# One layer of a diffusion backbone on 8 cores: the FFN's shift and scale computed on DVE, prelude and end of pooling in another order

### What does this kernel compute?

```python
def modulation(cond, w_mod, b_mod):
    m = jax.nn.silu(cond) @ w_mod + b_mod          # (1024,) @ (1024, 6144)
    return jnp.split(m[..., None, :], 6, axis=-1)

sh1_x, sc1_x, ga1_x, sh2_x, sc2_x, ga2_x = modulation(c, w_mod[i], b_mod[i])
sh1_c, sc1_c, ... = modulation(c_ctx, w_mod[i], b_mod[i])
hc = rmsnorm(ctx, g_pre_mix[i]) * (1.0 + sc1_c) + sh1_c
hx = rmsnorm(x, g_pre_mix[i]) * (1.0 + sc1_x) + sh1_x      # x: 2048 x 1024, ctx: 256 x 1024
# mixer: u_pool, u_lru, u_gate, g_pool, g_lru = split(h @ w_in)
#   y_pool: 2D window means (2, 4, 8, 16) minus identity, then a 256x256 matmul per group
#   y_lru:  4-tap conv, gates, scans in both directions, times gelu(u_gate); 8 blocks of 128 channels
mix_x = (sigmoid(g_pool) * (y_pool @ w_proj_pool) + sigmoid(g_lru) * (y_lru @ w_proj_lru)) @ w_out
x = x + ga1_x * rmsnorm(mix_x, g_post_mix[i])
fx = conv_ffn(rmsnorm(x, g_pre_ffn[i]) * (1.0 + sc2_x) + sh2_x, rows, GRID_W, p)
x = x + ga2_x * rmsnorm(fx, g_post_ffn[i])
```

### What was edited?

The FFN's shift and scale (modulation channels 3072 to 5119) leave the pooling stage. DVE multiplies transposed weight tiles with `silu(c)`, spread over the partitions, and sums along the row, in recurrent blocks 0 to 5; two buffers of 512 KB take the 16 tiles. The mixer's gate stays on TensorE (`mods(4)`, `mods(5)`); its gain is turned and stored in block 7 and not in block 2. `zg` of the pooling's seventh block and `zu(1)` change places with later work, and in the prelude `ident` is loaded ahead of the weights, and tile group 0 is read out of PSUM ahead of group 1's norm. The FFN's gate is computed as before, on TensorE in the FFN.

```diff
 # PE
-            e.wait_ge(*d_ident[0])
             cols = hold(s_der["bc"], 6)
             for q in R4:
...
+                if q == 1:
+                    e.wait_ge(*d_ident[0])
...
             pool_mix(3)
-            mods(6)
             project_pool("u", 4, R4)
-            mod_columns(6)
             project_pool("zg", 4, R4)
-            mods(7)
             project_pool("u", 5, R4)
-            mod_columns(7)
             pool_mix(2)
             project_pool("zg", 5, R4)
-            mods(8)
             project_pool("u", 6, R4)
-            mod_columns(8)
-            project_pool("zg", 6, R4)
-            mods(9)
+            project_pool("zg", 7, R4)
             project_pool("u", 7, R4)
-            mod_columns(9)
             pool_mix(1)
-            project_pool("zg", 7, R4)
...
             zu(0)
             conv(0)
-            zu(1)
+            project_pool("zg", 6, R4)
             for n in N8:
...
                 merge1p(n, 0)
+                if n == 0:
+                    zu(1)
                 gates(n, 1, 0)
...
-                if n == 2:
+                if n == 7:
                     e.wait_ge(*s_der["GG1"])
                     turn_gain(0, GG1, 6)
 # ACT
+            e.wait_ge(*d_crow[0])
+            e.activation(out=sx, in_=sx, func=AF.Silu).then_inc(*s_silu.tick(1))
...
             row_in(3)
+            hidden1(0)
             normed(1)
-            hidden1(0)
             normed(2)
 # DVE
+            hidden1(0)
             normed(1)
-            hidden1(0)
+            hidden1(1)
             normed(2)
-            hidden1(1)
+            hidden1(2)
             normed(3)
-            hidden1(2)
             hidden1(3)
...
+            def modulate(n, j):
+                if j < len(COND[n]):
+                    i = COND[n][j]
+                    e.wait_ge(*d_wm2[i % 2][i])
+                    e.scalar_tensor_tensor(out=wm2[i % 2], in0=wm2[i % 2], scalar=1.0, in1=sx, op0=ALU.mult, op1=ALU.mult,
+                                           accum_out=modx[:, i:i + 1]).then_inc(*s_cond.tick(i))
...
                 pregate(n, 1)
+                modulate(n, 0)
                 sums(n, 2)
-                if n == 1:
-                    e.wait_ge(*s_modA[9])
+                if n == 6:
+                    e.wait_ge(*s_cond.last)
+                    e.wait_ge(*s_modA[5])
...
+                modulate(n, 1)
                 if n < 7:
                     cast_in(n + 1)
                 if n < 6:
                     diag(e, n + 2)
+                modulate(n, 2)
                 scaled_in(n, 0)
 # with
+        COND = [[24, 25, 26], [27, 28, 29], [30, 31, 32], [33, 34, 35], [36, 37], [38, 39], [], []]
 # SP
+            e.dma_start(out=ident, in_=ident_d[:, :]).then_inc(*d_ident.tick(0))
             e.dma_start(out=vecs, in_=vecs_d[:, :]).then_inc(*d_vecs.tick(0))
-            for i in range(4):
+            for i in N8:
                 load_wm(i)
-            e.dma_start(out=ident, in_=ident_d[:, :]).then_inc(*d_ident.tick(0))
+            e.dma_start(out=sx, in_=crow.partition_broadcast(128)).then_inc(*d_crow.tick(0))
             e.dma_start(out=cn1, in_=cnt_d[0:1, :].partition_broadcast(128)).then_inc(*d_cn1.tick(0))
-            for i in range(4, 8):
-                load_wm(i)
...
+            def load_wm2(i):
+                if i > 25:
+                    e.wait_ge(*s_cond[i - 2])
+                else:
+                    e.wait_ge(pe_done, full["piece", 23])
+                e.dma_start(out=wm2[i % 2], in_=wmodt[i - 24]).then_inc(*d_wm2[i % 2].tick(i))
...
                 for t in R4:
                     if n and t == 2:
                         load_gel(n)
+                    if t == 3:
+                        for i in COND[n]:
+                            if i + 2 < 40:
+                                load_wm2(i + 2)
                     store_t1(n, t)
```

More of the change, by code:

```diff
@@ L81, in build_program @@
     cc = din("cc", [128, 16])
+    crow = din("crow", [1, D])
     vecs_d = din("vecs", [128, NV])
@@ L84, in build_program @@
     cnt_d = din("cnt", [1, 384])
-    wmod = din("wmod", [40, 128, 1024])
+    wmod = din("wmod", [24, 128, 1024])
+    wmodt = din("wmodt", [16, 128, 1024])
     wmodl = din("wmodl", [8, 128, 1024])
@@ L154, in build_program @@
         cp = Carve(arena, 88 * KB, 12 * KB)
-        ms_slots = [cp.f(1024) for _ in range(3)]
-        cp = Carve(arena, 88 * KB, 12 * KB)
+        sx = cp.f(1024)
         modrow = cp.f(2048)
+        wm2 = [modrow[:, 0:1024], modrow[:, 1024:2048]]
         cp = Carve(arena, 100 * KB, 54 * KB)
@@ L191, in build_program @@
         gst = [gel, xc[:, 0:T]]
-        ms_slots += [t1wf, arena[:, (154 + 9) * 256:(154 + 13) * 256]]
+        ms_slots = wm2 + [t1wf, arena[:, (154 + 9) * 256:(154 + 13) * 256]]
         cp = Carve(arena, 36 * KB, 32 * KB)
@@ L246, in build_program @@
         GO = [3, 2, 1, 0]
-        NCH = range(4, 10)
+        NCH = (4, 5)
+        COND = [[24, 25, 26], [27, 28, 29], [30, 31, 32], [33, 34, 35], [36, 37], [38, 39], [], []]
         MIXAT = {0: 0, 1: 1, 3: 2, 4: 3, 6: 4, 7: 5, 9: 6, 10: 7, 11: 8, 13: 9}
@@ L274, in build_program @@
         win_at = [("u", 0), ("u", 1), ("zg", 0), ("zg", 1), ("u", 2), ("zg", 2), ("zg", 3), ("u", 3),
-                  ("u", 4), ("zg", 4), ("u", 5), ("zg", 5), ("u", 6), ("zg", 6), ("u", 7), ("zg", 7)]
+                  ("u", 4), ("zg", 4), ("u", 5), ("zg", 5), ("u", 6), ("zg", 7), ("u", 7), ("zg", 6)]
         win_keys = [(k, BO[i]) for k, i in win_at]
         win_row = {("u", b): b for b in N8} | {("zg", b): 16 + b for b in N8}
-        d_vecs, d_ident, d_cc, d_cn1 = [count(n, [0], 16) for n in ("d_vecs", "d_ident", "d_cc", "d_cn1")]
+        d_vecs, d_ident, d_cc, d_cn1, d_crow = [count(n, [0], 16) for n in ("d_vecs", "d_ident", "d_cc", "d_cn1", "d_crow")]
         d_wm = [count("d_wm%d" % i, range(i, 16, 8), 16) for i in N8]
         d_xa = [count("d_xa%d" % g, range(XG[g][1]), 16) for g in range(5)]
-        d_ms = [count("d_ms%d" % i, range(16 + i, 40, 5), 16) for i in range(5)]
+        d_ms = [count("d_ms%d" % i, range(16 + i, 24, 4), 16) for i in R4]
+        d_wm2 = [count("d_wm2%d" % i, range(24 + i, 40, 2), 16) for i in R2]
         d_mg = [count("d_mg%d" % i, range(40 + i, 48, 3), 16) for i in range(3)]
@@ L291, in build_program @@
         d_gelS = [count("d_gelS%d" % i, BO[i::2], 16) for i in R2]
+        s_cond = count("s_cond", range(24, 40))
         d_gel = count("d_gel", N8, 16)
@@ L310, in build_program @@
         s_lam = count("s_lam", R2)
-        s_silu = count("s_silu", [0])
+        s_silu = count("s_silu", R2)
         s_sqA = count("s_sqA", range(18))
@@ L314, in build_program @@
         s_xnc = count("s_xnc", R2)
-        s_row = count("s_row", range(10))
+        s_row = count("s_row", range(6))
         s_modA = count("s_modA", [*NCH, "ga2"])
@@ L318, in build_program @@
         s_upool = count("s_upool", [(b, p) for b in BO for p in R2])
-        s_gel = count("s_gel", [(b, p) for b in BO for p in R2])
+        s_gel = count("s_gel", [(b, p) for b in BO[0:6] + [BO[7], BO[6]] for p in R2])
         s_ypool = count("s_ypool", [(g, p, ol) for g in GO for p in R2 for ol in R2])
@@ L453, in mods @@
                 for i in range(4 * q, 4 * q + 4):
-                    e.wait_ge(*d_ms[(i - 16) % 5][i])
-                    row_piece(i, ms_slots[(i - 16) % 5], out)
+                    e.wait_ge(*d_ms[i % 4][i])
+                    row_piece(i, ms_slots[i % 4], out)
             def mod_columns(q):
@@ L861, in act @@
             pool_out(3)
-            row_in(6)
             pool_in(4)
-            mod_in(6)
             gel_in(4)
-            row_in(7)
             pool_in(5)
-            mod_in(7)
             pool_out(2)
             gel_in(5)
-            row_in(8)
             pool_in(6)
-            mod_in(8)
-            gel_in(6)
-            row_in(9)
+            gel_in(7)
             pool_in(7)
-            mod_in(9)
             pool_out(1)
-            gel_in(7)
             def piece(key):
@@ L941, in act @@
             conved(0)
-            padded(1)
+            gel_in(6)
             e.wait_ge(*s_der["hb"])
@@ L952, in act @@
                 decay(n, 0)
+                if n == 0:
+                    padded(1)
                 gate_in(n, 1, 0)
@@ L1184, in gated @@
                 e.tensor_tensor(out=ylru3[:, n, :], in0=m2[1][:, CT:TT], in1=gel, op=ALU.mult).then_inc(*s_ylru.tick((n, 1)))
+            def modulate(n, j):
[4 more added lines that the diff above has]
+                                           accum_out=modx[:, i:i + 1]).then_inc(*s_cond.tick(i))
             cast_in(0)
+            e.wait_ge(*s_silu[1])
             for n in N8:
@@ L1537, in load_ms @@
             def load_ms(i):
-                if i > 20:
-                    e.wait_ge(pe_done, full["piece", i - 5])
+                if i > 19:
+                    e.wait_ge(pe_done, full["piece", i - 4])
                 elif i == 16:
```

(22 more changed lines are left out.)

### Where does the old version spend its time?

How to read it: one execution, slowest core, us unless ns; L and a number is a source line. 1 busy time by engine, 2 the same in 40 slices (tenths; PEclk the granted TensorE clock), 3 DMA queues, 4 the chain that set the end, 5 groups by cost and what they waited for, 6 DMA issues and landing times.

```text
span 1411.7 us, 17689 instructions; the slowest of 8 cores (1405.8 to 1411.7 us)
## 1 busy us (share of the span) xinstructions
PE 1227.4 (87%) x5826; PEld 558.5 (40%) x5826; DVE 1061.5 (75%) x825; ACT 625.3 (44%) x820; POOL 194.2 (14%) x336
## 2 busy tenths in 40 slices
PE   4769999979898996899978877898779999985898
PEld 0444333434343442344534433355334444432343
DVE  0259999327888888735545999999999999999422
ACT  1462323369899998314554563323233323332010
POOL 1012222000000000201113441111010111100000
PEclk9889999999999998899998998999999999998999
DMA  9926754412333242893434437685343343431122
GB/s 237 329 73 148 173 164 93 121 29 56 89 84 86 80 117 77 171 218 114 140 135 77 125 80 130 116 145 99 45 76 75 75 105 75 93 72 23 45 90 90
DMA packets 58905, 154.22 MB, mean 109 GB/s; under 512 B 6576, under 2 KB 8000, under 8 KB 56768
## 3 DMA queue, kind: packets, MB, share of 16 engines
q0 software_dynamic: 27680, 49.82, 24.0%
q1 hardware_dynamic: 31136, 103.27, 21.6%
HBM read 169.30 MB, written 33.56 MB: 144 GB/s over the span
## 4 chain that ended last, share of the span: by engine, by line
PE 57%; issue 17%; ACT 10%; DVE 9%; DMA 5%; SPq 0%; POOL 0%; ACTq 0%; DVEq 0%; POOLq 0%
PE psum L392 13%; PE psum L700 12%; PE psum L677 6%; DVE arena L1254 6%; PE psum L692 6%; PE psum L428 4%; PE psum L544 3%; DMA arena<-t1S 3%; PE psum L659 2%; ACT arena L1006 2%; PE psum L564 2%; PE psum L575 2%; PE psum L649 2%; PE psum L555 2%; ACT arena L917 1%
## 5 line engine op out<-in xcount | busy, mean ns | idle before, releaser
L1254 DVE SCALAR_TENSOR_TENSOR arena<-arena 128x1024 f32<-128x1024 f32 x384 | 464.5, 1283 | 12.5 <-ACT arena L1026 12.0
L392 PE MATMUL psum<-arena 128*128 128x512 bf16 x1024 | 241.8, 388 | 8.0 <-ACT arena L938 5.9
L677 PE MATMUL psum<-arena 128*128 128x512 bf16 x768 | 190.8, 406 | 52.4 <-ACT arena L1017 52.4
L692 PE MATMUL psum<-arena 128*128 128x512 bf16 x768 | 177.7, 385 | 16.1 <-DVE arena L1266 16.0
L700 PE MATMUL psum<-arena 128*128 128x512 bf16 x768 | 168.5, 379 | 1.6 <-DVE arena L1266 1.6
L392 PEld LDWEIGHTS psum<-arena 128*128 128x128 bf16 x1024 | 100.1, 100 | 135.0 <-issue 29.2
L677 PEld LDWEIGHTS psum<-arena 128*128 128x128 bf16 x768 | 77.4, 103 | 157.9 <-issue 84.1
L1031 ACT ACTIVATE arena<-arena 128x1024 f32<-128x1024 f32 x48 | 50.8, 1058 | 178.5 <-DVE arena L1254 178.5
L1026 ACT ACTIVATE arena<-arena 128x1024 f32<-128x1024 f32 x48 | 59.5, 1240 | 136.8 <-DVE arena L1266 136.7
L692 PEld LDWEIGHTS psum<-arena 128*128 128x128 bf16 x768 | 72.7, 99 | 101.7 <-issue 23.2
L700 PEld LDWEIGHTS psum<-arena 128*128 128x128 bf16 x768 | 75.0, 98 | 92.5 <-issue 2.1
(11 more groups left out here) (121 smaller groups left out, 1572.9 us busy)
## 6 DMA issues: line engine op xcount, KB each, us to landing
arena<-wup POOLq DMA_DIRECT2D x96, 256.0 KB, 4.8
arena<-wmod SPq DMA_DIRECT2D x40, 512.0 KB, 10.1
arena<-xtok SPq DMA_DIRECT2D x32, 512.0 KB, 13.6
arena<-win POOLq DMA_DIRECT2D x40, 256.0 KB, 5.4
gelS<-arena SPq DMA_DIRECT2D x8, 1024.0 KB, 7.7
arena<-gelS SPq DMA_DIRECT2D x8, 1024.0 KB, 4.8
t1S<-arena SPq DMA_DIRECT2D x32, 256.0 KB, 2.0
arena<-t1S SPq DMA_DIRECT2D x32, 256.0 KB, 4.6
```

The costliest lines, as they stand in the source:

```text
L392: i = e.matmul(out, wt[:, k * 128:(k + 1) * 128], src[:, k, :], start=k == 0, stop=k == 7)
L677: m = e.matmul(rows(out, 128), wgb[u % 3][:, k * 128:(k + 1) * 128], hf4[:, t0 + 4 * p:t0 + 4 * p + 4, k, :], start=k == 0, stop=k == 7)
L692: m = e.matmul(rows(out, 128), wub[u % 3][:, k * 128:(k + 1) * 128], hf4[:, t0 + 4 * p:t0 + 4 * p + 4, k, :], start=k == 0, stop=k == 7)
L1254: e.scalar_tensor_tensor(out=acc3s[u % 3], in0=gp3s[u % 3][:, dy:dy + 16, dx:dx + 64], scalar=V("ffn_conv_w", t * 24 + j), in1=acc3s[u % 3 ...
```

### What were the times without the change?

| what | us |
|---|---|
| time, median of 3 runs (lowest to highest) | 1413.85 (1412.58 to 1414.42) |
| the profiled execution's own time | 1413.19 |
| its span on the slowest core | 1411.7 (all cores 1405.8 to 1411.7) |
| busy: TensorE, DVE, ACT | 1227.4, 1061.5, 625.3 |
| first matmul starts, released by the load of `ident` | 20.4 |
| tokens 4 to 7 landed, as the chain shows it | 54.4 |
| DVE's first pooling pass starts | 103.4 |
| `zu(0)` on TensorE starts | 268.8 |
| one DVE operation of the FFN's taps (128x1024 f32, x384) | 1.283 |

### What did the forecast say?

Until the last pooled block two chains, TensorE's projections and DVE's pooling passes, were taken to bound the kernel. 1413.9 us, less 27 from prelude and pooling, plus 6 in the recurrent blocks, gave 1393 us; range 1384 to 1403.

### What happened to the run time?

Run time went down by 1.3%.

The change makes the kernel faster: the ratio to the kernel before is 0.9869 (95% interval 0.9860 to 0.9879), which on the 1413 us of before is about 1394 us. In some executions of either kernel a few cores show a lower granted clock and take longer (cores 6 and 7 in the profiled one of after, 1416.9 us), so the ratio compares only executions without that, and the plain median of all 20 after, 1416.75 us, is left aside. Rows of after are read on core 3, whose span was 1389.0 us (before: 1411.7 us, also core 3).

A forecast was written before the change was run, and what follows sets the result against it.

The forecast's parts named there:

- Who bounds the end of pooling: Pooling stage: of 31.8 us taken off TensorE, DVE's passes, filling 103 to 247 us, let only 12.24 us come free.
- Its instant for the first gates: Start of the recurrent blocks: first gates start near 254 us instead of 289, right behind the last pooled deviation near 253.
- Prelude, 9 us forecast: Before pooling: an earlier start and shorter rounds per token group together bring 9 us.
- an earlier start: Prelude: the identity matrix no longer holds the first matmul, but token loads are limited by bytes; some 3 us earlier.
- a shorter round per token group: Prelude: with scaling and freeing of the transposes' banks in the other order, about 10 us instead of 12.8; 6 us.
- The second block's upad projection: First recurrent block: the projection, moved from ahead of the first gates, is paid again there, 8 us; 27 of 35 left.
- The products on DVE: Recurrent blocks: 16 products nearly fit DVE's short waits; late third weight tiles lose 1 us per block, 6 in all.
- The other side, 1424 us: DVE limits every block, tile waits add 5 us to each of six, pooling leaves 20 us saved; chance of slower 0.04.

### Why was the prediction right, and which terms were not?

The main cause: the change takes 31.8 us of fp32 matmuls (rows and columns of the conditioning) off TensorE in the pooling stage, where TensorE had hardly a gap. DVE's window sums run nearly without a gap beside it and hold back over a third, so about 20 us reach the end. With the same matmuls put back and all else changed the time was that of the kernel before again (ratio 1.0008, 0.9999 to 1.0018, where the change has 0.9869). The rest of the change sums to nothing: 4 to 6 us won in the prelude, about 5 lost on weight tiles in the recurrent blocks.

**Who bounds the end of pooling: right.** The prediction said that DVE, busy from 103 to 247 us, would give only the 12.24 us in which it waited for TensorE. With the change that wait is gone, and TensorE waits 11.0 us for DVE instead. The bound did change hands: eight DVE operations less in the pooling (19.2 us) brought nothing in the kernel before (ratio 1.0007 to it) and 10 us in the changed one. It changed hands only as far as a tie: DVE's cast of the first recurrent block is done at 259.3 us and TensorE starts that block's gates at 259.7. That is why only 12 of the 16.6 us by which the shortened passes brought the cast forward reached the first scan. The prediction also left out a second wait that DVE had behind its last pooling pass, 8.74 us before the cast, for TensorE by way of ACT: 12.24 and 8.74 make the 21.0 us that the end of pooling gained beside the prelude. Its instant for the first gates did not suffer, since it set them right behind the last pooled deviation, and they came so (258.1 and 259.7 us).

The Trainium skill, "Perfetto Trace Analysis", section "Optimization Strategy", says that a kernel can have several regimes in which another engine is the most contended. The trace agrees: in the changed kernel the chain of waits that ended last lies on DVE from 99.65 to 201.65 us and on TensorE from 201.89 to 245.5 us. It adds that the second engine can stand close behind: of the 175 us from 95 to 270 us in the kernel before, TensorE was busy 173.9 and DVE 152.2.

**Prelude, 9 us forecast, 4 measured: the term that was mis-sized.** The prediction took some 3 us for an earlier start, as far as the token loads let it, and 6 for a shorter round per token group. The first, "the token loads are limited by bytes: some 3 us earlier", is the step that failed. The shorter round came, 9.25 us for 12.8: from the second group's scaling to the first pooling pass it is 30.0 us instead of 42.4. But that scaling began at 69.66 us instead of 61.01, 8.7 us later and not 3 earlier. The trace shows two things of the diff behind that, and the prediction priced neither:

- The new 512 KB copy of c now stands in the queue ahead of the tokens and of the ninth weight tile, which TensorE needs earlier than before. The ninth tile was issued at 17.1 and landed at 39.2 us. The copy is the smaller part of that: an estimate of 1.8 us, from its 512 KB and the 297 GB/s that the core moved in those 22 us. TensorE started at 10.96 for 20.45 us, stood idle for it 7.65 us, then ran 16 instructions in 9.87 us instead of 7.03, with the granted clock at 0.75 from 40 to 50 us, and reached the transposes at 58.9 instead of 54.3 us.
- ACT now reads group 0 out of PSUM before it squares group 1. Those squares waited for the transposes, and began at 63.19 instead of 54.52 us.

With the prelude put back, and only the spread copy loaded and activated behind the token norms, the first pooling pass came 6.2 us later and the scan of block 7 5.5 us later. The two parts, loads and order, were not tried apart.

On the clock, the Trainium skill, "TensorE: Matmul & The Clock Gate", section "What's actually happening", has only 1.2 and 2.4 GHz, the lower one after idle time. The trace agrees in this: behind 7.65 us without work the granted clock was 0.50 of full speed up to 45 us and 1.00 from 46 us on, and the 16 instructions took 2.84 us more.

**The second block's upad projection, 8 us forecast as paid again, 4 measured.** This projection (`zu(1)`) moved from ahead of block 0's gates into the block. The gates of block 0 could start at 259.7 instead of 289.1 us on core 3, 29.4 us earlier (forecast 35, as the prelude gave 5 less). At the scan of block 0 the lead was still 25.3 us, forecast 27. From the first gates to the scan, with 7.94 us more of matmuls, it is 44.88 us instead of 40.95 (core 3): TensorE's gaps shrank from 7.55 to 5.57 us, so 2.0 us of the projection went into them, and the other matmuls took 2.0 us less, at a mean granted clock of 0.96 for 0.92. The two errors, 5 too much and 4 too little, nearly cancel; that the sum was hit is partly luck.

**The products on DVE, 6 us forecast, 5 measured: right in size and in kind.** Without products and tiles the kernel took 1389.0 us, 5 us less (8 by the ratios, 4.5 by the spans). With the products and only the later tiles left out it took 1387.8 us (one run), and the scan of block 7 started at 543.9 us, as without products (544.1) and 4.9 us before the changed kernel's. So 21 us of DVE work (16 times 1.22 us and 0.08 for the sum's read) cost at most 1 us, since the products lie where DVE waited for ACT or TensorE. What costs is the third tile of blocks 0 to 3: two buffers, and the load issued only when the first product is done. DVE waited 0.36, 2.89, 0.86 and 1.25 us for it, 5.4 us in all (core 3); from block 4 on, with two products each, never.

**The other side, 1424 us: did not come.** It would have taken 5 us of tile wait in each of six blocks; the longest was 2.89 us.

### What carries over to other kernels?

Before work is taken off an engine without gaps, look at the second busiest engine in the same stretch: its own waits for the first are the most that comes free, here 12 of 31.8 us, and 9 more that it waited behind its last pooling pass. Work put onto an engine costs nothing if each piece is no longer than a wait that is already there, and its data has landed; check the time from the release of a buffer to its next use as well as the durations. And an earlier first matmul helps little when the next tiles still come through the same full queue: ask for each load which loads now stand before it.

### What did the runs show of the hardware that was not expected?

- A 512 KB weight tile issued at 17.1 us, with 2 MB of tokens and a 512 KB spread vector in front of it and more tiles behind, landed after 22 us. There the core moved 297 GB/s. From 290 to 560 us, at 113 GB/s, the 14 loads of the same size landed in 4.0 us on the median, 6.9 at most.
- Shortening DVE's pooling passes brought DVE's cast at the start of the recurrent blocks 16.6 us forward, and 10 us were left at their end. Most of the loss lay at once in block 0, where TensorE came 4.1 us behind the cast; an instant of one engine is not yet the lead of the stage.
